# Low halves of split weights written over their raw buffers, and small operations two splits later

## The edit

- Raw buffers: 10 in place of 6. The low half is written over the raw unit, so such a buffer is loaded again only when TensorE has used the unit. The high halves have 6 places of their own in place of the ring's 4.
- The small operations stand two units further on in the walks of ScalarE and VectorE (`BEHIND = 2`).
- The early buffers are 4 in place of 6; the value units of the first mix use the 10 main buffers only.
- The scores are computed with the keys in the column order in which the softmax is laid down, on the upper 64 partitions, so that one operation scales them in place of five; the window's -1e30 is put into the bias table on the host, and the add on GpSimd goes. The own tokens come in reverse, and the scans' directions follow.

```diff
-RAW, RING = 6, 4
+RAW, HIGH = 10, 6
+STARTED = 4
+BEHIND = 2
...
-EARLY = {POS["own", G_B, k]: POS["x", 0, 2 + 2 * k] for k in range(6)}
-EARLY_H = 4
+EARLY = {POS["own", G_B, k]: POS["x", 0, 2 + 2 * k] for k in range(4)}
...
-        b = min(free, key=lambda b: (free[b], b))
+        usable = [b for b in free if b < RAW] if PLAN[u][:2] == ("val", 0) else free
+        b = min(usable, key=lambda b: (free[b], b))
...
-        w_raw = sb("w_raw", [P, RAW, GW])
-        w_hl = sb("w_hl", [P, RING, 2, GW], F32R)
+        with ExitStack() as loaded:
+            w_raw = sb("w_raw", [P, RAW, GW], F32, loaded)
+        w_hl = sb("w_hl", [P, RAW + HIGH, GW], F32R)
...
+        def high(u):
+            return w_hl[:, RAW + (ORDER[u] - 1) % HIGH, 0:width(u)]
...
             def load(u):
                 v = RAW_BEFORE[u]
-                if v >= 0 and (PLAIN[v] or RAW_USE[u] == 1 and RAW_BUF[u] >= RAW):
+                if v >= 0:
                     sp.wait_ge(s["unit_done"], v + 1)
-                elif v >= 0:
-                    sp.wait_ge(s["lo_done"], ORDER[v])
...
-            def windowed_bias(h):
-                pool.wait_ge(s["bias_in"], 16 * (h + 1))
-                GT(b_in[:, :], b_in[:, :], win[:, :], ALU.add).then_inc(s["bias_ready"], 1)
...
             def split_hi(u):
...
-                if n >= RING:
-                    act.wait_ge(s["unit_done"], SPLIT[n - RING] + 1)
-                A(w_hl[:, n % RING, 0, 0:width(u)], raw(u), ACT.Copy).then_inc(s["hi_done"], 1)
+                if n >= HIGH:
+                    act.wait_ge(s["unit_done"], SPLIT[n - HIGH] + 1)
+                A(high(u), raw(u), ACT.Copy).then_inc(s["hi_done"], 1)
...
-            for u in range(RING, N_UNITS):
-                if not PLAIN[u]:
+            for u in range(STARTED, N_UNITS + BEHIND):
+                if u < N_UNITS and not PLAIN[u]:
                     split_hi(u)
...
+                u -= BEHIND
...
-                n, b = width(u), (ORDER[u] - 1) % RING
-                TT(w_hl[:, b, 1, 0:n], raw(u), w_hl[:, b, 0, 0:n].bitcast(F32),
-                   ALU.subtract).then_inc(s["lo_done"], 1)
+                TT(low(u), raw(u), high(u).bitcast(F32), ALU.subtract).then_inc(s["lo_done"], 1)
...
-                TT(k_t[:, :], ps[:, K_BANK, :], rstd[:, :], ALU.mult).then_inc(s["k_scaled"], 1)
+                TT(k_t[:, :].rearrange("p (t b c) -> p t b c", t=S // P, c=TILE_W), by_column(ps[:, K_BANK, :]),
+                   by_column(rstd[:, :]), ALU.mult).then_inc(s["k_scaled"], 1)
...
-                for t in range(tiles):
-                    STT(by_col[:, t, 0:rows - 1, :], other_rows(prob)[:, t], soft[:, 2:3], other_rows(rstd)[:, t], ALU.mult, ALU.mult)
-                STT(by_col[:, ::-1, rows - 1, :], own_row(prob), soft[:, 2:3], own_row(rstd), ALU.mult, ALU.mult).then_inc(s["p_ready"], 1)
+                STT(prob_col[:, :], prob[:, :], soft[:, 2:3], rstd_col[:, :], ALU.mult, ALU.mult).then_inc(s["p_ready"], 1)
...
-            for u in range(RING, N_UNITS):
-                if not PLAIN[u]:
+            for u in range(STARTED, N_UNITS + BEHIND):
+                if u < N_UNITS and not PLAIN[u]:
                     split_lo(u)
...
+                u -= BEHIND
...
-                        mm = MM(o, mix_hl[:, k % 2, h], w_hl[:, (ORDER[u] - 1) % RING, :, c], start=k == 0 and h % 2 == 0,
+                        first, second = RAW_BUF[u], RAW + (ORDER[u] - 1) % HIGH
+                        mm = MM(o, mix_hl[:, k % 2, h], w_hl[:, first:second + 1:second - first, c], start=k == 0 and h % 2 == 0,
```

More of the change, by code:

```diff
@@ L51 @@
 QW = 32
-QUERY0 = (32, 24, 8, 0)
+QUERY0 = (0, 8, 24, 32)
 QSTEP = OWN + 8
@@ L225, in build_program @@
     bias = dram("bias", [H, OWN, S])
-    window = dram("window", [OWN, S])
     pair_mask = dram("pair_mask", [P, NPAIR * OWN])
@@ L250, in build_program @@
         rstd_tok = sb("rstd_tok", [P, 4])
-        soft = sb("soft", [OWN, 3])
+        soft_p = sb("soft", [P, 3])
         head_rms = sb("head_rms", [OWN, H])
         x2_rms = sb("x2_rms", [OWN, 3])
-        w_raw = sb("w_raw", [P, RAW, GW])
-        w_hl = sb("w_hl", [P, RING, 2, GW], F32R)
+        with ExitStack() as loaded:
+            w_raw = sb("w_raw", [P, RAW, GW], F32, loaded)
+        w_hl = sb("w_hl", [P, RAW + HIGH, GW], F32R)
         g_tmp = sb("g_tmp", [OWN, GW])
         g_sum = sb("g_sum", [OWN, GW])
-        win = sb("win", [OWN, S])
         with ExitStack() as projecting:
@@ L266, in build_program @@
             nq_t = sb("nq_t", [P, H, OWN], F32, projecting)
-        spare_3 = sb("spare_3", [P, SPARE[3], GW])
+        with ExitStack() as loaded:
+            spare_3 = sb("spare_3", [P, SPARE[3], GW], F32, loaded)
+        spare_3_low = sb("spare_3_low", [P, SPARE[3], GW], F32R)
         with ExitStack() as projecting:
             own_hl = sb("own_hl", [P, KT, 2, OWN], F32R, projecting)
-        spare_0 = sb("spare_0", [P, SPARE[0], GW])
-        gate_h = sb("gate_h", [OWN, GW])
-        gate_n = sb("gate_n", [OWN, GW])
+        with ExitStack() as loaded:
+            spare_0 = sb("spare_0", [P, SPARE[0], GW], F32, loaded)
+        spare_0_low = sb("spare_0_low", [P, SPARE[0], GW], F32R)
+        with ExitStack() as start:
+            x_sq = sb("x_sq", [P, 4, S], F32, start)
+        with ExitStack() as gates:
+            both = sb("both", [P, 4, S], F32, gates)
+        x2_t = sb("x2_t", [P, KT, OWN])
+        y_t = sb("y_t", [P, KT, OWN])
         with ExitStack() as first:
@@ L278, in build_program @@
             att_n_hl = sb("att_n_hl", [P, 2, 4, H * QW], F32R, mixing)
-        spare_1 = sb("spare_1", [P, SPARE[1], GW])
-        spare_2 = sb("spare_2", [P, SPARE[2], GW])
+        with ExitStack() as loaded:
+            spare_1 = sb("spare_1", [P, SPARE[1], GW], F32, loaded)
+        spare_1_low = sb("spare_1_low", [P, SPARE[1], GW], F32R)
+        with ExitStack() as loaded:
+            spare_2 = sb("spare_2", [P, SPARE[2], GW], F32, loaded)
+        spare_2_low = sb("spare_2_low", [P, SPARE[2], GW], F32R)
         mix_hl = sb("mix_hl", [P, 2, H, 2, OWN], F32R)
@@ L284, in build_program @@
         with ExitStack() as mixing:
-            early_0 = sb("early_0", [P, EARLY_H, GW], F32, mixing)
+            with ExitStack() as loaded:
+                early = sb("early", [P, len(EARLY), GW], F32, loaded)
+            early_low = sb("early_low", [P, len(EARLY), GW], F32R, mixing)
         y_hl = sb("y_hl", [P, KT, 2, OWN], F32R)
@@ L290, in build_program @@
             x_in = sb("x_in", [P, KT, S], F32, start)
-            x_sq = sb("x_sq", [P, 4, S], F32, start)
         with ExitStack() as heads:
@@ L299, in build_program @@
             cum_o = sb("cum_o", [P, NOTH + 1], F32, heads)
-            cum_w = sb("cum_w", [P, 2, OWN + 1], F32, heads)
+            cum_w = sb("cum_w", [P, 2 * (OWN + 2)], F32, heads)
             far_m = sb("far_m", [P, OTHERS], F32, heads)
@@ L309, in build_program @@
             k_sq = sb("k_sq", [P, S], F32, heads)
-            k_rstd = sb("k_rstd", [OWN, S], F32, heads)
-            b_in = sb("b_in", [OWN, S], F32, heads)
-            prob = sb("prob", [OWN, S], F32, heads)
         merge = sb("merge", [OWN, 2, 2, GW])
@@ L315, in build_program @@
         x2 = sb("x2", [OWN, D])
[L316 to L319, removed]
         o_t = sb("o_t", [P, 2, H, OWN])
+        gate_h, gate_n = (both[0:OWN, n:n + 2].rearrange("p n c -> p (n c)") for n in (0, 2))
+        prob, k_rstd, b_in, rstd_col = (both[OWN:P, n] for n in range(4))
+        soft = soft_p[OWN:P]
         pair_w = lev_q[:, 0:NPAIR * OWN]
@@ L331, in build_program @@
             ownk_ready levq_ready levk_ready far_ready inner_done far_done masked pair_sum fold_set folded placed
-            k_squared k_scaled ms_done k_log k_rstd_ready bias_in bias_ready s_done s_scaled s_biased s_max s_exp
+            k_squared k_scaled ms_done k_log k_rstd_ready bias_in s_done s_scaled s_biased s_max s_exp
             s_recip p_ready p_turned p_placed att_hi att_lo mix_hi mix_lo
@@ L344, in build_program @@
         LOW, OML, FML = lbw[:, 0, :], lbw[:, 3, :], lbw[:, 4, :]
-        CONSTS = 16 * 5
+        CONSTS = 16 * 4
         def raw(u):
@@ L349, in raw, with low @@
             for place, n in ((w_raw, RAW), (spare_0, SPARE[0]), (spare_1, SPARE[1]), (spare_2, SPARE[2]), (spare_3, SPARE[3]),
-                             (early_0, EARLY_H), (early_1, len(EARLY))):
+                             (early, len(EARLY))):
+                if b < n:
+                    return place[:, b, 0:width(u)]
+                b -= n
+        def high(u):
+            return w_hl[:, RAW + (ORDER[u] - 1) % HIGH, 0:width(u)]
+        def low(u):
+            b = RAW_BUF[u]
+            for place, n in ((w_hl, RAW), (spare_0_low, SPARE[0]), (spare_1_low, SPARE[1]), (spare_2_low, SPARE[2]),
+                             (spare_3_low, SPARE[3]), (early_low, len(EARLY))):
                 if b < n:
@@ L359, in halves, with by_column @@
```

(52 more changed lines are left out.)

## The computation

```
h = rms(x, norm_g);  u = h @ w_in            # 512 x 2048 by 2048 x 13312, float32
hq, hi, hf_fwd, hf_bwd, hgate, nq, nk, nv, ngate, m_a, m_b = split(u)
f = lb + (1 - lb) * sigmoid(z);  k = (1 - lb) * sigmoid(-z)       # per direction
oa = gla_scan(silu(hq), k_f, hi, log f_f) + reversed scan with k_b, f_b    # 8 heads
ya = (rms(oa, hgrn_onorm) * silu(hgate)) @ w_branch_a
q = rms(nq, na_qnorm);  kk = rms(nk, na_knorm)                    # 8 heads of 128
s = q kk^T * 128**-0.5 + bias inside an 8 x 16 window, else -1e30
yb = ((softmax(s) @ nv) * silu(ngate)) @ w_branch_b
x = x + (sigmoid(m_a) * ya + sigmoid(m_b) * yb) @ w_out
x = x + (p @ w_ple) * sigmoid(rms(x, ple_norm) @ w_ple_gate)
```

## Baseline

| | |
|---|---|
| median of 3 runs | 770.08 us (769.95 to 770.92) |
| profiled execution, its own time | 777.12 us |
| its span, slowest core (core 3) | 775.6 us |
| span of the 8 cores | 764.6 to 775.6 us |
| mean granted clock, median of each die | 0.926 and 0.947 |
| TensorE matmuls busy | 686.6 us (89%) |
| VectorE busy | 561.0 us (72%) |
| ScalarE busy | 469.6 us (61%) |
| GpSimd busy | 57.2 us (7%) |
| moved by DMA | 179.83 MB, mean 232 GB/s |

### Profiler output for the unedited kernel

The page is one execution under the profiler, slowest core; times in us unless marked ns, Lnnn a source line. Parts: engine busy times, 40 slices in busy tenths (PEclk is TensorE's granted clock), DMA queues, the critical chain, the costliest instruction groups (busy, mean ns, idle before and its releaser), DMA issues.

```text
span 775.6 us, 11053 instructions; the slowest of 8 cores (764.6 to 775.6 us)
## 1 busy us (share of the span) xinstructions
PE 686.6 (89%) x3316; PEld 512.0 (66%) x3316; DVE 561.0 (72%) x705; ACT 469.6 (61%) x588; POOL 57.2 (7%) x84
## 2 busy tenths in 40 slices
PE   2897988899998987997997998799789999899993
PEld 1585867687886875875775785588688954444441
DVE  3766788787767767767867758777578888766754
ACT  4867666666475575575664565666567766554751
POOL 1012000102002102102001010100000000000001
PEclk9998878888888998999999999999889999999997
DMA  8755988574574584585585473879776998799961
GB/s 248 257 169 161 300 264 279 189 222 165 188 254 164 197 270 158 178 282 187 170 283 193 138 226 122 281 266 274 274 284 194 316 317 298 245 321 342 324 246 27
DMA packets 52858, 179.83 MB, mean 232 GB/s; under 512 B 6096, under 2 KB 6096, under 8 KB 52736
## 3 DMA queue, kind: packets, MB, share of 16 engines
q1 hardware_dynamic: 51280, 174.11, 68.2%
q0 software_dynamic: 1520, 5.02, 2.5%
HBM read 177.53 MB, written 1.57 MB: 231 GB/s over the span
## 4 chain that ended last, share of the span: by engine, by line
PE 53%; ACT 13%; issue 12%; DVE 11%; DMA 6%; POOL 4%; ACTq 1%; DVEq 0%; SPq 0%; POOLq 0%
PE ps L1115 9%; PE ps L1116 8%; ACT w_hl L475 7%; PE ps L1122 6%; PE ps L1133 5%; PE ps L1135 5%; PE ps L1134 5%; DVE w_hl L703 4%; POOL lev_k L433 4%; DMA w_raw<-weights 2%; DMA spare<-weights 2%; PE ps L1168 2%; PE ps L1169 2%; PE ps L1151 2%; PE ps L1152 2%
## 5 line engine op out<-in xcount | busy, mean ns | idle before, releaser
L703 DVE TENSOR_TENSOR w_hl<-w_raw,w_hl 128x1024 fp32r<-128x1024 f32 (+1 forms) x236 | 274.1, 1180 | 108.5 <-ACT w_hl L475 107.7
L475 ACT ACTIVATE w_hl<-w_raw 128x1024 fp32r<-128x1024 f32 (+1 forms) x236 | 234.5, 1016 | 143.6 <-PE ps L1116 60.3
L1133 PE MATMUL ps<-h_hl,w_hl 128*128 128x512 f32 (+1 forms) x384 | 146.9, 383 | 26.6 <-DVE w_hl L703 26.4
L1135 PE MATMUL ps<-h_hl,w_hl 128*128 128x512 f32 (+1 forms) x384 | 141.4, 368 | 0.0
L1134 PE MATMUL ps<-h_hl,w_hl 128*128 128x512 f32 (+1 forms) x384 | 141.4, 368 | 0.0
L1115 PE MATMUL ps<-w_hl,own_hl 128*128 128x512 f32 x256 | 112.1, 438 | 21.4 <-DVE g_sum L717 13.2
L1133 PEld LDWEIGHTS ps<-h_hl,w_hl 128*128 128x128 f32 x384 | 76.7, 200 | 47.8 <-issue 37.7
L1116 PE MATMUL ps<-w_hl,own_hl 128*128 128x512 f32 x256 | 108.1, 422 | 0.0
L703 DVE TENSOR_TENSOR w_hl<-spare,w_hl 128x1024 fp32r<-128x1024 f32 (+1 forms) x68 | 74.5, 1115 | 25.5 <-ACT w_hl L475 25.4
L475 ACT ACTIVATE w_hl<-spare 128x1024 fp32r<-128x1024 f32 (+1 forms) x68 | 65.0, 971 | 37.4 <-PE ps L1116 17.0
L1134 PEld LDWEIGHTS ps<-h_hl,w_hl 128*128 128x128 f32 x384 | 77.0, 200 | 12.1 <-issue 2.2
(11 more groups left out here) (204 smaller groups left out, 1005.9 us busy)
## 6 DMA issues: line engine op xcount, KB each, us to landing
w_raw<-weights SPq DMA_DIRECT2D x229, 512.0 KB, 5.1
spare<-weights SPq DMA_DIRECT2D x73, 512.0 KB, 7.7
x_in<-x_feat SPq DMA_DIRECT2D x8, 512.0 KB, 13.2
w_raw<-x_tok SPq DMA_DIRECT2D x13, 256.0 KB, 4.7
early<-weights SPq DMA_DIRECT2D x6, 512.0 KB, 7.0
spare<-x_col SPq DMA_DIRECT2D x10, 256.0 KB, 6.5
w_raw<-x_col SPq DMA_DIRECT2D x6, 256.0 KB, 7.3
b_in<-bias POOLq DMA_DIRECT2D x8, 128.0 KB, 2.9
```

The source lines that it names most:

```text
L475: A(w_hl[:, n % RING, 0, 0:width(u)], raw(u), ACT.Copy).then_inc(s["hi_done"], 1)
L703: TT(w_hl[:, b, 1, 0:n], raw(u), w_hl[:, b, 0, 0:n].bitcast(F32), ALU.subtract).then_inc(s["lo_done"], 1)
L1133: MM(out_ps, hi(u, c), h_hl[:, kk, 0, tok], start=kk == 0, stop=False)
L1135: mm = MM(out_ps, lo(u, c), h_hl[:, kk, 0, tok], start=False, stop=kk == KT - 1)
```

## Measured

Change in run time: -1.2%.

The changed kernel takes 762.07 us (median of 4 runs) beside 770.50 us for the kernel before; the ratio is 0.9882 (95% interval 0.9847 to 0.9917), which is 9.1 us of 770.5. The forecast was 752 us, a gain of 18. The direction was right and the gain half of the forecast. The medians take in every run, the ratios only those in which no die ran slow at a lower clock.

The account below looks back on a forecast made before the run. The prediction took TensorE as the bound, with its idle time and clock to be won: 770 - 21 (split waits) - 2 (scores) + 4 (clock) + 1 (tail) = 752 us, range 739 to 765.

Parts of the forecast that it names:

- the term of 21 us: TensorE's waits for split weights: six high places and later small operations remove 21 of about 28 us outside the start-up.
- one of 2 us: Computing the scores: fewer operations on VectorE and one add less on GpSimd, allowed 2 us of gain.
- Where TensorE is bound: Whole kernel: TensorE is the bound, busy 686.6 of 775.6 us; only its 89 us idle and its clock can be won.
- The waits for low halves: TensorE waiting for split weights, 41.5 us in 29 waits: 21 us removed, the 13.0 us start-up wait kept.
- The waits for g_sum: TensorE waiting for partial sums, 13.2 us: at places fixed against TensorE, so they stay.
- The scores: Fewer operations on VectorE (72% busy) and GpSimd (7%); neither sets the end, so 2 us gained.
- The tail: From 600 to 650 us DMA is 0.97 busy: little gain, and two early buffers fewer may cost 1 us.
- The reach of the loads: Loading of weights ahead of TensorE: ten units before and ten after, so the reach is kept.
- The clock: TensorE's granted clock, 0.77 between 100 and 150 us: a denser stream of matmuls loses 4 us.

## Review

### Why the prediction missed half of the gain

The forecast was 752 us, a gain of 18 (range 739 to 765 us); measured were 762.07 us beside 770.50, a gain of about 9. That the time lies in the range is luck as far as the mechanism goes: the term of 21 us brought nothing in sum, and one of 2 us brought five times as much.

**What the outcome was made of.** The kernel got about 9 us faster (ratio 0.9882), and that is what its cheaper scores are worth; the rest of the change cancels. With ten raw buffers and the new scores, but four places for high halves and no delay, the ratio was 0.9886 (0.9837 to 0.9936); with the old cost of the scores given back to that kernel (five operations of VectorE in place of one, and an add on GpSimd) it was 1.0025 (1.0003 to 1.0047). The difference is 1.4%, 10.7 us of 770.5, by the two intervals about 6 to 15 us, and the two ratios come from two chips; on the second chip the kernel with the new scores, with four late buffers left unused as well, had 0.9869. The six places and the delay, the core of the change, cancel. Six places without the delay gave 0.9621, that is 20 us less than with four places (0.9886 - 0.9621 = 2.65%); the delay of two splits took all of it back (0.9621 to 0.9882, 2.61%, 20 us). By stage the nine us show elsewhere, because the delay moves time: it makes the heads longer by as much as places and scores make them shorter (423.8 us before, 424.5 after), and shortens the branches, the output and the gate stage. The cheaper scores were not put into the kernel before by themselves.

**Where TensorE is bound.** The prediction took TensorE's 686.6 busy us as the bound, and its idle time as what can be won. But the heads, more than half of the span, are set by the walks of ScalarE and VectorE, the order in which each takes the splits and the small operations: with the change the waits for low halves in the heads fell from 20.8 to 4.1 us (mean of the 8 cores), those for g_sum rose from 16.2 to 37.8 us, and the heads took 424.5 us after 423.8.

**The waits for low halves.** Forecast: 21 us of them removed. Measured: 42.2 to 19.3 us, 22.9 us less. That term was right as a wait. As time it was there too, from the six places: without the delay they took 20 us off the kernel with four. (In the heads, 22.2 us shorter there, 7.8 us are fewer waits for low halves, 6.0 fewer for g_sum, and 6.4 less busy time of TensorE, for which no run gives the reason.) With the delay, which the prediction counted as a help for the same term, nothing of it was left.

**The waits for g_sum.** This is the step that failed. Before a new group TensorE waits until ScalarE has copied and VectorE has added the partial sums of an earlier one (g_sum). The prediction put these waits down as unchanged: they "stand at places fixed against TensorE and stay". They are fixed in the walks of ScalarE and VectorE, and every split put ahead of the copy and the addition makes them later for TensorE. The waits at the start of a group went from at most 3.2 us each to at most 8.3 us on the slowest cores, and all waits for g_sum from 16.2 to 37.8 us (mean of the cores). With the copy and the addition alone put back past two splits, and everything else of the change kept, the kernel took 750.2 us and the heads 402.4 us; with no small operation delayed it took 742.9 us and the heads 397.2 us. The prediction lumped "six high places and the small operations two splits later" as one help; they are two things, of opposite sign here.

The Trainium skill, Perfetto Trace Analysis, section Optimization Strategy, says that the same gap repeating on the engine that should be saturated can mean too few buffers for the next tile. The trace agrees for the waits for low halves, which more places took away, but not for the gaps of 3.4 to 8.3 us that stand at the start of four groups on the slowest core: they repeat as well, and moving two operations removed them with the buffers unchanged.

**The scores.** Forecast: 2 us, because VectorE is busy for only 72% of the span and GpSimd for 7%. Measured: 10.7 us, the parts of both engines together (no trace shows an engine held up longer by GpSimd's). The term was mis-sized by a factor of five. The five operations of a head cost 14.2 us in eight heads and the one 6.0 us, 8.2 us more, and TensorE waited 9.9 us more for low halves. An average of 72% says little of an engine whose walk is in order and whose work others wait for.

The Trainium skill, Perfetto Trace Analysis, section Optimizing Scalar/DVE Operations, says that grouping into larger operations can improve throughput if the engine is saturated. Here it paid with VectorE at 72%.

**The tail.** Forecast: 1 us longer, bound by DMA and with two early buffers fewer. Measured: the branches 7.3 us shorter, the output 0.5, the gate stage 2.6 (48.2 to 40.9, 45.1 to 44.6, 58.5 to 55.9 us). It is the delay that does it. All three kernels with the delay took 40.9 us for the branches, all five without it 48.1 to 48.6 us, whatever the buffers. On every core of the five kernels without it TensorE waited 4.4 or 4.5 us for low halves within the branches, on every core of the three with it for none. In the kernel with four places and no delay, from 603 to 658 us on core 1:

```profile
PE ps L1126 <- DVE spare_low L723: 3.6, 3, 2.2
PE ps L1126 <- DVE early_low L723: 0.9, 1, 0.9
```

The changed kernel has no such wait in its branches. Some of the rest is the clock: with the delay every core had 1.00 in the branches, without it most had 0.96 or 0.97 and took 48.4 to 48.8 us, and the few at 1.00 took 47.2 or 47.3. Why the waits are gone is argued and not shown by a run of its own: when a group ends, ScalarE stops for its last unit, with three later units split without the delay and five with it, and TensorE works on those while the sums are made. In the heads the same delay does harm because the next group wants those sums at once.

**The reach of the loads.** Forecast: it stays at ten units and matters little. Not using four late buffers, which leaves less reach than the kernel before had, changed nothing with four places and no delay (ratios 0.9886 and 0.9869), but cost the changed kernel about 12 us (0.9882 to 1.0044), of which the profiles show 6.9 us in the gate stage and 3.3 us in the mixing; some of it may be the lower granted clock of those runs. Whether the six places or the delay makes the kernel need them was not tried.

**The clock.** Forecast: 4 us lost to a denser stream of matmuls. The granted clock did fall in the heads (on the die with the slowest core from 0.89 or 0.90 to 0.87), but what that cost stays open. In the changed kernel the four cores at 0.87 took 427.1 to 429.7 us for the heads and the four at 0.92 or 0.93 took 415.4 to 425.8; in the kernel before, six cores at 0.89 or 0.90 took 424.7 us on average and two at 0.95 or 0.96 took 420.9. That a denser stream is the reason is not shown: in the kernel before, TensorE was busy for 48.53 of the 50 us from 600 to 650 us at a clock of 1.00, and for 45.35 of those from 100 to 150 us at 0.77.

### What to carry to other kernels

Where engines work through units in order with small operations between them, a deeper ring and a later place for the small operations are two changes: test each alone. Before a small operation is put later, ask who waits for its result and how soon; one that frees a bank for the very next group belongs ahead of the splits, one that nobody needs soon belongs behind them. When a wait goes away and the time stays, look for the wait that grew by as much.

### What was not expected of the hardware

Cores with different clocks can take the same time for the heads. In the kernel before, two cores took 421.3 us each from the first to the last own unit. Their stretches from 55 to 480 us (PE, PEld, DVE, ACT, POOL busy, granted clock, DMA share, GB/s), core 2 first:

```profile
55.00:480.00 425.00, 387.14 (x1940) 304.63 (x1938) 320.04 (x411) 267.45 (x321) 46.02 (x64) 0.90 0.65 211
```

```profile
55.00:480.00 425.00, 376.77 (x1936) 293.06 (x1936) 319.53 (x410) 265.09 (x320) 46.40 (x64) 0.96 0.67 212
```

The core with the clock at 0.96 did the same work in 10.4 us less of matmul time and waited 10 us longer for VectorE (47.8 instead of 37.8 us of waits in the heads). Here a higher clock only made the waits for another engine longer, and this could have been read from the trace before the change, as a sign that TensorE's work was not all that bound the heads. It is no rule: the other cores at 0.89 or 0.90 took 421.8 to 430.1 us in the same execution, and in the kernel with four places, no delay and four late buffers unused the six cores at 0.96 took 416.5 to 417.8 us and the two at 0.91 took 425.0 and 425.5.

Smaller operations also cost more than their share: with the new scores and with the old cost given back, 64 x 512 elements took 750 ns in one operation of VectorE, and 4 x 434 + 294 = 2030 ns in five.
